# Low parts of the down projection's weights: a negative on ScalarE and an adding transfer in place of VectorE's subtraction

**Profile.** How to read it: one execution, slowest core, us unless ns; L and a number is a source line. 1 busy time by engine, 2 the same in 40 slices (tenths; PEclk the granted TensorE clock), 3 DMA queues, 4 the chain that set the end, 5 groups by cost and what they waited for, 6 DMA issues and landing times.

```text
span 2180.9 us, 27191 instructions
## 1 busy us (share of the span) xinstructions
PE 2163.1 (99%) x10826; PEld 1843.2 (85%) x10826; DVE 1715.9 (79%) x1938; ACT 1083.7 (50%) x1144; POOL 22.2 (1%) x24
## 2 busy tenths in 40 slices
PE   9999999999999999999999999999999999999998
PEld 7899988888888888888888999888888888888886
DVE  5576774788898888889755866747888898888887
ACT  5454543554454445445443645445555454545544
POOL 0000000000000000000000000000000000000000
PEclk9999999999999999999999999999999999999999
DMA  7543455556655665665555434555556655565664
GB/s 258 179 140 118 145 174 193 174 193 202 202 192 193 198 205 192 200 204 193 193 181 164 150 113 159 174 175 192 193 193 196 206 195 192 194 208 194 195 206 158
DMA packets 221680, 402.77 MB, mean 185 GB/s; under 512 B 13441, under 2 KB 53665, under 8 KB 221473
## 3 DMA queue, kind: packets, MB, share of 16 engines
q1 hardware_dynamic: 220880, 400.90, 56.1%
q10 hardware_dynamic: 720, 0.78, 0.1%
HBM read 399.54 MB, written 2.10 MB: 184 GB/s over the span
## 4 chain that ended last, share of the span: by engine, by line
PE 96%; DMA 2%; issue 1%; DVE 1%; ACT 1%; SPq 0%; DVEq 0%; ACTq 0%; POOLq 0%; POOL 0%
PE bank L1015 19%; PE bank L1017 19%; PE bank L1016 19%; PE bank L694 10%; PE bank L696 10%; PE bank L695 10%; PE bank L654 2%; DMA stage<-in_w_in 1%; PE bank L819 1%; DMA stage<-in_w_down 1%; PE bank L760 0%; PE bank L883 0%; ACT w_hi L1178 0%; PE bank L871 0%; PE bank L761 0%
## 5 line engine op out<-in xcount | busy, mean ns | idle before, releaser
L1535 DVE TENSOR_TENSOR w_lo<-stage,w_hi 128x2048 fp32r<-128x2048 f32 (+4 forms) x319 | 679.5, 2132 | 273.2 <-ACT w_hi L1178 272.6
L1178 ACT ACTIVATE w_hi<-stage 128x2048 fp32r<-128x2048 f32 (+4 forms) x319 | 569.4, 1787 | 392.2 <-DMA stage<-in_w_down 194.5
L694 PE MATMUL bank<-w_hi,xt_hi 128*128 128x512 f32 (+4 forms) x1048 | 376.0, 359 | 4.3 <-DVE xt_lo L1596 3.1
L696 PE MATMUL bank<-w_hi,xt_lo 128*128 128x512 f32 (+4 forms) x1048 | 369.0, 352 | 0.0
L695 PE MATMUL bank<-w_lo,xt_hi 128*128 128x512 f32 (+4 forms) x1048 | 368.6, 352 | 0.0
L1015 PE MATMUL bank<-w_hi,xt_hi 128*128 128x512 f32 x812 | 316.5, 390 | 0.1
L1017 PE MATMUL bank<-w_hi,xt_lo 128*128 128x512 f32 x812 | 316.0, 389 | 0.0
L1016 PE MATMUL bank<-w_lo,xt_hi 128*128 128x512 f32 x812 | 315.9, 389 | 0.0
L1015 PE MATMUL bank<-w_hi,f_hi 128*128 128x512 f32 x696 | 273.2, 392 | 2.2 <-DVE kept L2019 1.8
L1017 PE MATMUL bank<-w_hi,f_lo 128*128 128x512 f32 x696 | 271.1, 390 | 0.0
L1016 PE MATMUL bank<-w_lo,f_hi 128*128 128x512 f32 x696 | 270.9, 389 | 0.0
(11 more groups left out here) (258 smaller groups left out, 2821.3 us busy)
## 6 DMA issues: line engine op xcount, KB each, us to landing
stage<-in_w_gate SPq DMA_DIRECT2D x176, 512.0 KB, 3.8
stage<-in_w_up SPq DMA_DIRECT2D x176, 512.0 KB, 4.7
stage<-in_w_down SPq DMA_DIRECT2D x174, 512.0 KB, 4.5
stage<-in_w_in SPq DMA_DIRECT2D x96, 384.0 KB, 3.7
stage<-in_w_out SPq DMA_DIRECT2D x64, 512.0 KB, 4.5
stage<-in_w_in SPq DMA_DIRECT2D x54, 512.0 KB, 4.6
stage<-in_w_in SPq DMA_DIRECT2D x16, 320.0 KB, 3.4
stage<-in_w_q_b SPq DMA_DIRECT2D x12, 384.0 KB, 3.5
```

What stands on the lines that cost most here:

```text
L694: pe.matmul(acc, a, wh[:, i, :], start=first and i == 0, stop=False)
L696: mm = pe.matmul(acc, b, wh[:, i, :], start=False, stop=last and i == len(kts) - 1)
L1178: act.activation(w_hi[s][:, 0:kts * cols], stage[s][:, 0:kts * cols], ACT.Copy).then_inc(hi_made[s], 1)
L1535: vec.tensor_tensor(w_lo[s][:, 0:kts * cols], stage[s][:, 0:kts * cols], w_hi[s][:, 0:kts * cols].bitcast(F32), ALU.subtract).then_inc(lo_ ...
```

**Old kernel.**

| | before |
|---|---|
| time, median of three | 2186.06 us |
| profiled execution: time, span | 2182.7 us, 2180.9 us |
| TensorE busy | 2163.1 us (99%) |
| VectorE busy | 1715.9 us (79%) |
| ScalarE busy | 1083.7 us (50%) |
| GpSimd busy | 22.2 us (1%) |
| loads' queue, share of the 16 DMA engines | 56.1% |
| read from HBM | 399.54 MB |

**Reference program.**

```python
h2 = _rmsnorm(x, ffn_norm[l])
ff = silu(h2 @ w_gate[l]) * (h2 @ w_up[l])
x = x + ff @ w_down[l]
```

**Modification.** For the down projection's units of chunks 0 to 9 in both layers (80 units), `w_lo` is no longer made by VectorE. ScalarE writes `w_hi` from `stage` as before, then writes `-w_hi` into `w_lo`, which overwrites `stage`. GpSimd waits for that, and issues a transfer that reads the same 1 MB of weights from HBM a second time and adds it to `w_lo` in place. TensorE waits for that transfer with a semaphore for each of the four column chunks. The down units of chunk 10, and all units of gate and up, are made as before.

```diff
--- before.py
+++ after.py
@@ -415,6 +415,7 @@
         x_added = sem("x_added")
         down_made = sem("down_made")
+        low_in = [sem(f"low_in{c}") for c in range(4)]
         ms_made, rstd_made = sem("ms_made"), sem("rstd_made")
         xn_act, xn_vec, gain_taken = sem("xn_act"), sem("xn_vec"), sem("gain_taken")
         xt_hi_made = sem("xt_hi_made")
@@ -470,6 +471,11 @@
         def sets_of(n):
             return SECOND_SETS if n < U_BODY else SETS
+        def by_transfer(n):
+            return U_SECOND + 8 <= n < U_LAST and (n - U_SECOND) % BODY >= 8
         def in_set(n):
@@ -1104,7 +1110,7 @@
                             pe.wait_ge(act_made, layer * (FF_CHUNKS * NT) + NT * (f + 2))
                     n = n0 + c
                     s = n % 4
-                    pe.wait_ge(lo_made[s], made(layer * QUADS + n // 4, n) + turn)
+                    pe.wait_ge(low_in[c], 16 * (layer * (FF_CHUNKS - 1) + 1) + 16 * f)
                     for k in range(4):
                         for t in range(NT):
                             mm = product(DOWN_BANKS[c][t], tuple(x[0][:, k, t * P:(t + 1) * P] for x in (f_hi, f_lo)),
@@ -1400,6 +1406,13 @@
                     quad = layer * QUADS + n // 4 + turn
+                    if by_transfer(n):
+                        s = n % 4
+                        act.wait_ge(full[s], made(quad, n) * 32)
+                        act.activation(w_hi[s][:, :], stage[s][:, :], ACT.Copy).then_inc(hi_made[s], 1)
+                        act.wait_ge(hi_made[s], made(quad, n))
+                        act.activation(w_lo[s][:, :], w_hi[s][:, :].bitcast(F32), ACT.Copy, scale=-1.0).then_inc(lo_made[s], 1)
+                        return
                     if not in_set(n):
                         round_unit(quad, n)
                         if between:
@@ -1519,6 +1532,20 @@
                         if name == "diff_rms":
                             power(f"diff{arg}", 6)
                 power("norm2", NT, rstd_x)
+                def add_low(f, c):
+                    n = (U_SECOND if f == 0 else U_BODY) + 8 + c
+                    s, turn = n % 4, 3 * (f - 1) if f else 0
+                    pool.wait_ge(lo_made[s], made(layer * QUADS + n // 4, n) + turn)
+                    pool.dma_start(w_lo[s][:, :].rearrange("p (k n) -> p k n", k=4),
+                                   w_down[layer, f * NCH:(f + 1) * NCH, c * NCH:(c + 1) * NCH]
+                                   .rearrange("(k p) n -> p k n", p=P), accum_op=ALU.add).then_inc(low_in[c], 16)
+                for f in range(FF_CHUNKS - 1):
+                    for c in range(4):
+                        add_low(f, c)
             for t in range(NT):
                 pool.wait_ge(ms_made, DEPTH * len(POW) + t + 1)
                 pool.tensor_tensor(rstd_x[:, t:t + 1], ms[:, t:t + 1], halves[:, t:t + 1], ALU.pow).then_inc(rstd_made, 1)
```

**Estimate beforehand.** TensorE was taken to bound the kernel where the change acts. From 2186 us, 50 us of late landings were added and 3 us of spared waits taken off, giving about 2233 us, range 2183 to 2350.

**Outcome.** New time over old: 1.129, so slower.

The changed kernel takes 2466.46 us (median of four runs, 2460.57 to 2474.87) against 2185.68 us before: ratio 1.129, 95% interval 1.126 to 1.132. That is 281 us more, 14.0 us for each of the 20 groups of four down units.

A forecast was written before the change was run, and what follows sets the result against it.

The forecast's parts named there:

- What bounds the kernel: Feed-forward body: TensorE streams without a gap, 100.00 us busy in 100, so 183 us off VectorE gives about 3 us.
- two waits of TensorE for VectorE: TensorE's waits: 1.2 us for low parts VectorE made, 1.8 us for its gate and up combination.
- The slack: First down chunk: ScalarE's negative ends near 720.9, TensorE takes the chunk at 727.41, leaving 6.5 us.
- 9 us for issue, transfer and landing: Adding transfer under load: estimated 9 us, 2.5 us over the slack in each of 20 chunk groups, 50 us in all.
- a remark that adding might cost double: DMA engines, 0.60 busy before: share goes to 0.80 if adding costs as much as copying, 1.0 if double.
- The prediction's other way: Adding transfer lands within 6.5 us like the plain load, TensorE never waits, 2184 us; chance of within 0.2%: 0.27.

**Why the prediction was wrong.**

The prediction had the direction right, and also the link that costs (the landing of the adding transfer against the slack ahead of TensorE). It had the size far too small: it gave 2233 us (2183 to 2350), and the kernel takes 2466 us.

- **What bounds the kernel.** It said that TensorE streams without a gap in the feed-forward loop, and that taking 183 us of subtractions from VectorE is worth about 3 us, the sum of two waits of TensorE for VectorE. The first half held. The gain did not show: with the changed order but without any second transfer, the kernel took 2191 us against 2186, although VectorE was busy 174 us less. The larger of the two waits, 1.8 us for the combination of gate and up, was 4.7 us in that run. The other, 1.2 us for low parts, was out of the change's reach: its two stretches end at 107.6 and 1188.0 us, in each layer before the feed-forward loop.

- **The slack.** It put the time between ScalarE's negative and TensorE's first use at 6.5 us. This held: with an adding transfer for the first unit of a group alone, the transfer landed 13.1 us after issue, and TensorE waited 6.75 us for it, so that some 6.4 us were spare.

- **The step that failed: 9 us for issue, transfer and landing, hence 2.5 us a group.** The first adding transfer of a group landed after 13.0 us (median of 20; 12.0 us over all 80), and after 13.1 us where it was the only one in its group. TensorE waited 6.6 us for it in each group, 132 us in all, where the prediction had 50. The 9 us were given without a working: a plain load's 5.2 us stood beside them, and a remark that adding might cost double, which was carried into the mean share of the engines and not into the landing. Measured: a transfer that adds 1 MB takes 5.75 us of all sixteen DMA engines, the same transfer without the addition 3.47 us. The adding transfer then runs beside more of the loads: these took some 5 us of all sixteen engines while a group's first adding transfer was under way, and 1.5 us while its first plain one was. Without the addition the first landed after 5.6 us, inside the slack. The prediction's other way, in which the transfer lands within 6.5 us, thus came true for a plain transfer of the first unit and not for an adding one. The Trainium skill's page "Collectives: The Full Stack" (section "The bandwidth ceiling: the fold count and why AG ≠ RS ≠ AR") says of the collective ReduceScatter, which sums, that it is slower than AllGather, which copies, because "the add needs **two source reads**", and has a measured ratio of 1.93 there. The 5.75 to 3.47 us here, a ratio of 1.66 for a transfer within one core, go the same way; no run here shows that the reason is the same.

- **Left out: the clock.** While TensorE waits some 6 us, its granted clock falls from 1.00 to 0.50, from 2.4 to 1.2 GHz, and it stays there for some of the work that follows. TensorE's busy time is 79.9 us more for the same matmuls, 4.0 us a group. It worked at the lower level for 146 us of the changed kernel's profile and 9 us of the one before; at half speed that is an estimate of 68 of the 79.9 us. The prediction counted only the wait.

- **Left out: the units behind.** It counted the overrun once a group. TensorE also waited ahead of the fourth unit in every group, 2.6 us each and 52 us in all. The ordinary load of the third unit was late: in the group read from the trace it landed 11.5 us after its issue, where that load took 4.9 us in a group of the kernel before, and ScalarE idled 7.1 us for it. GpSimd issued the third unit's adding transfer 11.4 us after the second's, where the first two were 5.6 us apart. Two transfers a group, for the first and the third unit, cost 2373 us, four cost 2466: 94 us come with the other two.

The main cause, outright: TensorE waits in every group for a low part that now comes through a DMA transfer, and that transfer adds, so that it occupies the engines 1.66 times as long as a copy, and the first of a group lands after 13 us where 6.5 were spare. In steps of one ladder: without the second transfer 2191 us; with a quarter of it 2216; with all of it but without adding 2301; adding, 2466. The addition is worth 165 us, the second reading 110, the moved work of ScalarE and VectorE 5. In the profile of the changed kernel the waits for these transfers (193.1 us) and the longer busy time (79.9 us) make 273 of the 277.9 us by which it grew.

Occupation of the engines counts by itself as well: the same 80 adding transfers into a spare buffer, put beside the kernel before, one after the other and with no engine of the computation waiting for them, cost 105 us. How much of the changed kernel's loss is late loads and how much late landings was not taken apart; there the two come together. That the engines' time grows because the old contents have to be read was not shown here; only the time itself was.

**What to carry to other kernels.**

Work that moved here from an engine with time to spare onto a transfer gained nothing, because the bound engine had hardly waited for that engine; look up the waits for it first. A transfer that comes between two engines is a link in the chain: set its landing, beside the traffic that is there, against the slack in the timeline, for the first unit of a row above all. A landing can be estimated from the transfer's engine time and the share of the engines that the loads leave: with the loads at 0.60, 5.75 / 0.40 = 14.4 us for the adding transfer, where 13.0 was measured for the first of a group, and 3.47 / 0.40 = 8.7 us for the plain one, where the median was 8.0. This estimate was made after the fact, and the first plain transfer of a group, at 5.6 us, does not follow it. Where the bound engine then stands still for microseconds, add what its clock costs after the wait, here 2 to 4 us a group.

**What had not been expected of the hardware.**

- Full DMA engines moved 222 to 267 GB/s with adding transfers among the loads and 352 to 394 GB/s with plain ones.
- One adding transfer of 1 MB, alone in its group, landed as late (13.1 us) as the first of four did (13.0 us), and made the load of a neighbouring unit so late that ScalarE idled 8.0 us for it.
- The Trainium skill's page "DMA: Bandwidth & Descriptors" (section "Anatomy of one DMA — SWDGE (gpsimd) path") fits a transfer from GpSimd as 2.0 us plus the bytes at 436 GB/s, an estimate of 4.4 us for 1 MB. Here, beside the loads, the plain transfer took 8.0 us in the median (5.6 us for the first of a group) and the adding one 12.0, so the measurement decides against that figure under load.
- Nine matmuls started in the 4 us after a wait of 6.9 us, at a granted clock of 0.50, where mostly 17 or 18 start in 4 us at 1.00.
